# Loading a layer's projection weights by casting DMAs from GpSimd, with the norm weight moved from the weights to the activations

## The chip, the cores and the metric

The kernel runs on the 8 cores of one Trainium2 chip. Each core works alone on its own share: one of the 8 prompt sequences (2048 tokens) and 16 of the 128 sampled sequences (8 tokens each, 128 rows in all). The metric is the device time of the slowest core, in microseconds (us).

## What is computed

Two layers and a last norm. Layer 0 is gated linear attention, layer 1 a chunked gMLP. What bears on the change is the beginning of layer 0:

```python
def rmsnorm(x, g):
    y = xf * lax.rsqrt(jnp.mean(xf * xf, axis=-1, keepdims=True) + EPS)
    return (y * g).astype(x.dtype)
...
h = rmsnorm(x, norm_g[0])
proj = h @ w_in                      # 1024 -> q 512, k 512, v 1024, gate 1024, a_low 16
q = q * (GLA_DK ** -0.5)
log_a = log_sigmoid(a_low @ w_a_up + b_a_up) / 16
...
out = (rmsnorm(o, g_onorm) * silu(gate)) @ w_out
```

The norm weight g belongs to the 1024 inputs, and the scale of q is a constant (DK is 128). Both can be multiplied into the columns or rows of the weights, into h, or, for the scale, into the factor exp(cum) by which q is multiplied in the chunked recurrence.

## The kernel before, in words

**Tiling.** The 128 sampled rows are tile 0, the prompt's 2048 tokens are tiles 1 to 16 (NT = 17). A tile is kept turned, features on partitions: x and h are [128, 8, 128], eight blocks of 128 features by 128 tokens. All 17 tiles go through layer 0 (the GLA part), then all through layer 1. There is no compiler's scheduler: each engine has a list of calls written out by hand, with semaphores between them, and executes it in order.

**Weights of layer 0 (W_A).** They lie in HBM in float32 as 32 pieces of [128, 1024] (512 KB), four to a block of 512 columns, in the order `WA_ORDER`: v0, v1, q, k, gate 0, gate 1, and two blocks of w_out. Before, SP loads each piece (`load_wA`, L822) to one of 7 staging buffers, and an engine casts it to bfloat16 at its final place and multiplies it by the norm weight, for q also by the scale (`cast_A`: L1588 on POOL for every even piece, L908 on ACT for pieces 1, 5, 9 and so on, L1178 on DVE for 3, 7, 11 and so on). Piece i cannot be loaded before piece i - 7 is cast. The load order is written out at L840 to L859: x0, two pieces, x1, two pieces, x2, x3, the constants, then the rest.

**The prologue.** PE begins with tiles 0 to 3 together, weight block by weight block, so that it can work while the weights come in: v0 of four tiles, v1 of four, q, k, gate 0, gate 1. PE waits for a block only at its first use (`weights_A`). `gla_v` and `gla_g` are products with 512 columns (`rows`, L421), `gla_q`, `gla_k` and `gla_out` have 128 columns (`columns`, L427). Between them stand the transposes that prepare the second layer's spatial matrix (`setup_ws`, L449 to L456), which need small copies by DVE (L1208).

**The way to h.** For each tile ACT squares x (`h_square`, L923), DVE or POOL adds the squares in three steps (`h_sum`, L1218, L1596), PE sums over the partitions (`h_rsum`, L473 or L465), ACT makes 1/rms (`h_rs`, L929, L931), and DVE scales x into h (`h_scale`): one multiplication for the whole tile in layer 0 (L1235), eight `scalar_tensor_tensor` that also take in the norm weight in layer 1 (L1231). Then PE makes a_low (L481), DVE copies it (`gla_alow`, L1244), PE makes the gate logits (L490), ACT its softplus (L937, L939), DVE the running sum (`gla_scan`, L1253), POOL a difference (`gla_dif`, L1608), ACT the exponentials (L945 to L964).

**Small constants.** ACT issues three transfers first: `vecs` (the norm weights), `w_alow` and `waug_rows` (17 rows of 2 KB, L1066). DVE waits for each of them in `cast_alow` and `init` (L1183, L1188), which stand ahead of the first `h_scale` in DVE's list.

**Behind the prologue.** Tiles 4 to 16 go through layer 0 in a loop. In eight of its stages two sample states each are loaded, updated and stored (`sample_state` on DVE, L1342). POOL casts the state (`gla_Sbf`, L1615). The weights of layer 1 are loaded there by POOL with casting DMAs (`load_wB`, L1619), straight from float32 in HBM to bfloat16 at their place. PSUM's eight banks are handed out in a ring (`fresh`): PE waits for a bank until its last user has emptied it.

Of the kernel before, what the change touches and what calls it, by code (L numbers as in the profile page):

```python
# [6 lines left out]
F32 = mybir.dt.float32  # L7
# [60 lines left out]
def build(NTP=16):  # L68
# [45 lines left out]
    ngq = pa.alloc([8], F32)  # L114
# [157 lines left out]
    GON8, DUMMY, ONE_AP, EPS_AP = sm(0, 8), sm(8), sm(9), sm(10)  # L272
    SSQ4, LNV4, RS4 = [sm(12, 4), sm(16, 4)], [sm(20, 4), sm(24, 4)], [sm(28, 4), sm(32, 4)]
# [15 lines left out]
    wA_in = [sem("wA_in%d" % i) for i in range(NSA)]  # L289
    wB_in = [sem("wB_in%d" % i) for i in range(8)]  # L290
# [92 lines left out]
    def wA_stage(i):  # L383
        return wstage[i % NSA].rearrange("p (k n) -> p k n", k=2)

    def wA_scale(i):
        b, kp = WA_ORDER[i // 4], i % 4
        return (ngq if b == 0 else vecT if b < 6 else GON8)[:, 2 * kp:2 * kp + 2]
# [5 lines left out]
    def casted_A(i):  # L394

        n = i // 4
        return [(castA_pool, 2 * n + 1), (castA_act, n + 1), (castA_pool, 2 * n + 2), (castA_dve, n + 1)][i % 4]
# [20 lines left out]
    def _(pe):  # L418
# [39 lines left out]
        def h_rsum(i):  # L458
            ps = fresh(pe, "rs", i)
            if i == 0:  # L460
                pe.wait_ge(init_pool, 6)
# [64 lines left out]
        def gla_kdec(t):  # L526
            fresh(pe, "kr", t)
            pe.wait_ge(kd_dve, t + 1)
            if t == 0:
                pe.wait_ge(init_dve, 5)  # L530
# [273 lines left out]
    def _(sp):  # L804
# [17 lines left out]
        def load_wA(i):  # L822
            if i >= NSA:
                sp.wait_ge(*casted_A(i - NSA))
            sp.dma_start(out=wstage[i % NSA], in_=wA_d[WA_ORDER[i // 4] * 4 + i % 4]).then_inc(wA_in[i % NSA], 16)

        def load_S(bq):
            if bq < NSB:
                sp.wait_ge(castA_dve, 8)
                sp.wait_ge(castA_pool, 16)  # L830
                sp.wait_ge(castA_act, 8)
# [9 lines left out]
        load_wA(0)  # L841
        load_wA(1)
        load_x(1)
        load_wA(2)
        load_wA(3)
# [54 lines left out]
    def _(act):  # L900
        def cast_A(i):
            act.wait_ge(wA_in[i % NSA], 16 * (i // NSA + 1))
            if i == 1:
                act.wait_ge(vec_in, 16)
            elif i == 9:
                act.wait_ge(init_dve, 3)
# [34 lines left out]
        def gla_expq(t):  # L941
# [3 lines left out]
            act.activation(out=flat(ecT), in_=cum_buf(t), func=AF.Exp, scale=-1.0 / 16).then_inc(eq_act, 1)  # L945
# [125 lines left out]
        cast_A(1)  # L1071
# [8 lines left out]
        cast_A(5)  # L1080
# [8 lines left out]
        cast_A(9)  # L1089
# [6 lines left out]
        cast_A(13)  # L1096
# [4 lines left out]
        cast_A(17)  # L1101
        gla_expk(3)
        h_rs(4)
        cast_A(21)
# [70 lines left out]
    def _(dve):  # L1175
        def cast_A(i):
            dve.wait_ge(wA_in[i % NSA], 16 * (i // NSA + 1))
# [3 lines left out]
        def cast_alow():  # L1181
            dve.wait_ge(alow_in, 16)
            dve.tensor_tensor(out=w_alow[:, :, :], in0=alow_st.rearrange("p (k n) -> p k n", k=8),  # L1183
                              in1=vecT[:, 0:8].unsqueeze(2).to_broadcast([128, 8, 16]), op=ALU.mult).then_inc(alow_w, 1)

        def init():
# [7 lines left out]
            dve.wait_ge(init_dve, 3)  # L1194

        def init_ident():
            dve.wait_ge(init_pool, 6)
# [23 lines left out]
        def h_scale(i):  # L1221
# [541 lines left out]
```

## Time and profile before

| | us |
|---|---|
| median of 3 runs | 635.87 |
| lowest, highest | 635.65, 636.61 |
| the profiled execution | 633.83 |
| its span, slowest core (core 3) | 632.3 |
| span of the fastest core | 626.4 |
| PE busy | 592.0 (94%) |
| DVE busy | 422.6 (67%) |
| ACT busy | 350.9 (56%) |
| POOL busy | 263.9 (42%) |

The span goes from a core's first to its last instruction. Busy time is the time in which an engine had at least one instruction under way; matmuls are pipelined and their ends modelled. The granted clock is the share of TensorE's full clock that the chip let it have, 1.00 or 0.50 at any moment (2.4 or 1.2 GHz). The engines are PE (TensorE), DVE (VectorE), ACT (ScalarE), POOL (GpSimd) and SP, which here only issues DMAs. PEld is PE's loading of weights. An arrow names what ended an engine's idle time.

### The profile page before, as it was taken

How to read it: one execution, taken by the hardware profiler on the slowest of the kernel's cores; microseconds unless marked ns; L12 is line 12 of the kernel's file. 1: busy time of each engine (PE TensorE's matmuls, PEld its weight loads, DVE VectorE, ACT ScalarE, POOL GpSimd, SP SyncE). 2: the span in 40 equal slices, each digit the busy share in tenths (PEclk: the TensorE clock that was granted, in tenths of full speed). 3: DMA queues.
4: the chain of work that ended last, by engine and by line, in shares of the span. 5: the costliest groups of instructions: out<-in, count | busy, mean ns of one | idle time of the engine just before them, and what ended most of it. 6: DMA issues, size and time to landing. Idle time of an engine off the chain costs nothing.

```text
span 632.3 us, 20226 instructions; the slowest of 8 cores (626.4 to 632.3 us)
## 1 busy us (share of the span) xinstructions
PE 592.0 (94%) x7370; PEld 465.7 (74%) x7370; DVE 422.6 (67%) x887; ACT 350.9 (56%) x704; POOL 263.9 (42%) x300
## 2 busy tenths in 40 slices
PE   1889988999999999999999899999999999999984
PEld 1538546777667777778777788888888888888874
DVE  3664847677766677574666887777777777777753
ACT  3563566568766667763667525555555555555441
POOL 3442933133132333243555135555555555555440
PEclk9988999999999999999999899999999999999997
DMA  8974644555777676276468930022222222220001
GB/s 237 328 256 153 194 166 183 174 173 153 216 197 211 158 178 162 84 151 151 63 132 208 269 135 3 35 69 73 74 76 77 96 68 80 72 68 36 36 35 67
DMA packets 33714, 83.73 MB, mean 132 GB/s; under 512 B 11329, under 2 KB 11969, under 8 KB 33618
## 3 DMA queue, kind: packets, MB, share of 16 engines
q1 hardware_dynamic: 20256, 71.84, 34.4%
q0 software_dynamic: 4608, 8.39, 8.8%
q10 hardware_dynamic: 8754, 2.22, 2.9%
q8 instruction: 61, 1.00, 0.6%
q14 instruction: 35, 0.29, 0.1%
HBM read 61.99 MB, written 26.74 MB: 140 GB/s over the span
## 4 chain that ended last, share of the span: by engine, by line
PE 87%; DVE 6%; issue 3%; ACT 2%; DMA 1%; POOLq 0%; DVEq 0%; POOL 0%; ACTq 0%
PE ps L427 47%; PE ps L421 26%; PE ps L481 1%; PE ps L579 1%; PE ps L543 1%; PE ps L473 1%; PE ps L644 1%; PE ps L433 1%; PE ps L546 1%; DMA main<-x 1%; PE ps L553 1%; PE ps L523 1%; PE ps L586 1%; DVE main L1428 1%; PE ps L490 1%
## 5 line engine op out<-in xcount | busy, mean ns | idle before, releaser
L427 PE MATMUL ps<-main 128*128 128x128 bf16 x5440 | 316.7, 220 | 9.0 <-DVE main L1324 3.5
L427 PEld LDWEIGHTS ps<-main 128*128 128x128 bf16 x5440 | 309.1, 98 | 13.0 <-issue 9.9
L421 PE MATMUL ps<-main 128*128 128x512 bf16 x816 | 191.3, 385 | 0.5 <-DVE main L1178 0.4
L421 PEld LDWEIGHTS ps<-main 128*128 128x128 bf16 x816 | 78.7, 99 | 85.5 <-issue 5.8
L1596 POOL TENSOR_TENSOR main<-main 128x512 f32<-128x512 f32 (+2 forms) x90 | 75.1, 835 | 63.3 <-ACT main L923 54.7
L1634 POOL TENSOR_TENSOR main<-main 128x512 f32<-128x512 f32 (+2 forms) x48 | 39.3, 820 | 108.1 <-ACT main L1054 103.6
L971 ACT ACTIVATE main<-ps 128x512 bf16<-128x512 f32 x34 | 20.1, 595 | 80.7 <-PE ps L421 79.4
L1608 POOL TENSOR_TENSOR main<-main 128x512 f32<-128x512 f32 x17 | 18.6, 1094 | 97.3 <-DVE main L1253 86.5
L929 ACT ACTIVATE main<-ps,main 128x128 f32<-128x128 f32 x34 | 12.4, 365 | 78.9 <-PE ps L473 76.5
L1253 DVE TENSOR_TENSOR_SCAN main<-main 128x512 f32<-128x512 f32 x17 | 22.3, 1310 | 38.6 <-ACT main L939 38.6
L1414 DVE TENSOR_TENSOR main<-ps,main 128x512 f32<-128x512 f32 x34 | 23.4, 691 | 35.9 <-PE ps L427 35.9
L1626 POOL TENSOR_TENSOR main<-main 128x512 bf16<-128x512 f32 x34 | 42.4, 1269 | 7.0 <-DVE main L1404 7.0
L982 ACT ACT_TABLE_LOAD x32 | 41.1, 1283 | 3.2 <-POOL main L1565 2.7
L1054 ACT ACTIVATE main<-main 128x512 f32<-128x512 f32 x34 | 21.3, 627 | 38.6 <-DVE main L1419 38.6
L1615 POOL CAST main<-main 128x1024 bf16<-128x1024 f32 x15 | 24.5, 1634 | 42.7 <-DVE main L1307 35.4
L1588 POOL TENSOR_TENSOR main<-main 128x1024 bf16<-128x1024 f32 x16 | 33.7, 2109 | 17.4 <-DMA main<-w_gla 17.4
L1428 DVE SCALAR_TENSOR_TENSOR main<-main 128x128 f32<-128x128 f32 x136 | 37.1, 346 | 3.1 <-ACT main L1062 3.1
L1359 DVE BATCH_NORM_STATS2 main<-ps 128x6 f32<-128x512 f32 x34 | 23.8, 699 | 21.7 <-PE ps L421 21.7
L1231 DVE SCALAR_TENSOR_TENSOR main<-main 128x128 bf16<-128x128 f32 x136 | 37.8, 350 | 0.0
L923 ACT ACTIVATE main<-main 128x1024 f32<-128x1024 f32 x34 | 35.5, 1047 | 3.0 <-DMA main<-x 2.9
L1316 DVE SCALAR_TENSOR_TENSOR main<-ps,main 128x256 bf16<-128x256 f32 x64 | 26.5, 477 | 14.0 <-ACT main L998 13.9
L1332 DVE TENSOR_TENSOR main<-main,ps 128x512 f32<-128x512 f32 x32 | 21.9, 686 | 20.3 <-PE ps L427 20.2
(116 smaller groups left out, 757.7 us busy)
## 6 DMA issues: line engine op xcount, KB each, us to landing
main<-w_gla SPq DMA_DIRECT2D x32, 512.0 KB, 8.8
main<-x SPq DMA_DIRECT2D x17, 512.0 KB, 7.1
y<-main SPq DMA_DIRECT2D x17, 512.0 KB, 5.0
main<-st SPq DMA_DIRECT2D x16, 512.0 KB, 4.5
x_kept<-main SPq DMA_DIRECT2D x16, 512.0 KB, 5.3
sts<-main SPq DMA_DIRECT2D x16, 512.0 KB, 3.4
main<-w_cmlp POOLq DMA_DIRECT2D x32, 256.0 KB, 7.8
main<-x_kept SPq DMA_DIRECT2D x16, 512.0 KB, 4.3
```

The costliest lines, as they stand in the source:

```text
L421: done = pe.matmul(ps[:, 0:512], lhsT=hT[:, kt, :], rhs=w3[:, kt, :], start=(kt == 0), stop=(kt == 7))
L427: done = pe.matmul(ps[:, n * 128:(n + 1) * 128], lhsT=w3[:, kt, n * 128:(n + 1) * 128], rhs=hT[:, kt, :], start=(kt == 0), stop=(kt == 7))
L923: act.activation(out=sq_buf(i)[:, :], in_=flat(xH(i)), func=AF.Square).then_inc(sqh_act, 1)
L982: act.activation(out=DUMMY, in_=ONE_AP, func=AF.Exp).then_inc(dummy_act, 1)
L1231: done = dve.scalar_tensor_tensor(out=hT_buf(i)[:, k, :], in0=xH(i)[:, k, :], scalar=vecT[:, 8 + k:9 + k], in1=rsb[i % 2], op0=ALU.mult, o ...
L1316: dve.scalar_tensor_tensor(out=og[:, hsl(h)], in0=banks[bk("o", (t, h // 2))][:, (h % 2) * 256:(h % 2) * 256 + 256], scalar=RS4[t % 2][:, ...
L1428: done = dve.scalar_tensor_tensor(out=yo[p][:, k, :], in0=xB(t)[:, k, :], scalar=vecT[:, 26 + k:27 + k], in1=frsb[p], op0=ALU.mult, op1=AL ...
L1588: pool.tensor_tensor(out=wA_dst(i), in0=wA_stage(i), in1=wA_scale(i).unsqueeze(2).to_broadcast([128, 2, 512]), op=ALU.mult).then_inc(castA ...
L1596: pool.tensor_tensor(out=sqh[:, 0:n], in0=sqh[:, 0:n], in1=sqh[:, n:2 * n], op=ALU.add).then_inc(add_pool, 1)
L1615: pool.tensor_copy(out=flat(Sbf), in_=flat(Sst)).then_inc(Sbf_pool, 1)
L1626: pool.tensor_tensor(out=xhalf(zT[t % 2], j), in0=four(mz[:, half(j)]), in1=four(ubuf[t % 2][:, half(j)]), op=ALU.mult).then_inc(z_pool, 1)
L1634: pool.tensor_tensor(out=sqy[:, 0:n], in0=sqy[:, 0:n], in1=sqy[:, n:2 * n], op=ALU.add).then_inc(addy_pool, 1)
```

## The change

- The first six blocks (24 of the 32 pieces) are loaded by POOL, with DMAs that cast from float32 to bfloat16 on their way to the final place, and are no longer scaled. POOL issues 12 of them ahead of all its other work, 4 behind `gla_dif(0)` and 8 behind `gla_dif(1)`. PE waits for the four transfers of a block by a semaphore of its own.
- The 24 loads by SP and the 24 casts on POOL, ACT and DVE are gone. The eight pieces of w_out are loaded by SP and cast with their scale as before, at their old places in the three lists; SP waits for the k block before it loads them.
- The norm weight goes into `h_scale`, which in layer 0 becomes eight `scalar_tensor_tensor` as in layer 1. `cast_alow` becomes a copy.
- The scale of q becomes a bias, -0.5 ln 128, of the exponential by which q is multiplied; POOL sets it by one more memset.

The diff, cut to its core. The numbers of `init_pool` and `init_dve` that others wait for are shifted accordingly, the casts on ACT and DVE not shown (pieces 9, 13, 17, 21 and 11, 15, 23) go in the same way, and `load_wA`, `load_S`, `casted_A` and `cast_A` count from piece 24.

```diff
-    ngq = pa.alloc([8], F32)
...
+    LNQ = sm(11)
...
+    wAd_in = [sem("wAd_in%d" % i) for i in range(6)]
...
     def wA_stage(i):
-        return wstage[i % NSA].rearrange("p (k n) -> p k n", k=2)
+        return wstage[(i - 24) % NSA].rearrange("p (k n) -> p k n", k=2)
...
     @block.tensor
...
         def weights_A(b):
+            if b < 6:
+                pe.wait_ge(wAd_in[b], 64)
+                return
             for i in range(4 * b, 4 * b + 4):
                 pe.wait_ge(*casted_A(i))
...
     @block.sync
...
         load_x(0)
-        load_wA(0)
-        load_wA(1)
         load_x(1)
-        load_wA(2)
-        load_wA(3)
         load_x(2)
         load_x(3)
         sp.dma_start(out=cst[:, 0:NCD], in_=const_d).then_inc(cst_in, 16)
-        for i in range(4, 8):
-            load_wA(i)
         sp.dma_start(out=wsall[:, :, :], in_=cws_d.rearrange("g t s -> t g s")).then_inc(ws_in, 16)
-        for i in range(8, 12):
-            load_wA(i)
         load_x(4)
-        for i in range(12, 32):
+        sp.wait_ge(wAd_in[3], 64)
+        for i in range(24, 32):
             load_wA(i)
         load_x(5)
...
     @block.scalar
...
-            act.activation(out=flat(ecT), in_=cum_buf(t), func=AF.Exp, scale=-1.0 / 16).then_inc(eq_act, 1)
+            act.activation(out=flat(ecT), in_=cum_buf(t), func=AF.Exp, scale=-1.0 / 16, bias=LNQ).then_inc(eq_act, 1)
...
         h_rs(0)
-        cast_A(1)
         h_square(1)
...
         gla_softplus(1)
-        cast_A(5)
         gla_v(1, 0)
...
     @block.vector
...
         def cast_alow():
             dve.wait_ge(alow_in, 16)
-            dve.tensor_tensor(out=w_alow[:, :, :], in0=alow_st.rearrange("p (k n) -> p k n", k=8),
-                              in1=vecT[:, 0:8].unsqueeze(2).to_broadcast([128, 8, 16]), op=ALU.mult).then_inc(alow_w, 1)
+            dve.tensor_copy(out=w_alow[:, :, :], in_=alow_st.rearrange("p (k n) -> p k n", k=8)).then_inc(alow_w, 1)
...
-            dve.tensor_scalar(out=ngq[:, 0:8], in0=vecT[:, 0:8], scalar1=float(DK ** -0.5), scalar2=None,
-                              op0=ALU.mult).then_inc(init_dve, 1)
...
         def h_scale(i):
...
-            if i >= NT:
-                for k in range(8):
-                    done = dve.scalar_tensor_tensor(out=hT_buf(i)[:, k, :], in0=xH(i)[:, k, :], scalar=vecT[:, 8 + k:9 + k],
-                                                    in1=rsb[i % 2], op0=ALU.mult, op1=ALU.mult)
-                done.then_inc(hT_dve, 1)
-                return
-            dve.tensor_tensor(out=hT_buf(i), in0=xH(i), in1=rsb[i % 2].unsqueeze(1).to_broadcast([128, 8, 128]),
-                              op=ALU.mult).then_inc(hT_dve, 1)
+            c = 8 if i >= NT else 0
+            for k in range(8):
+                done = dve.scalar_tensor_tensor(out=hT_buf(i)[:, k, :], in0=xH(i)[:, k, :], scalar=vecT[:, c + k:c + k + 1],
+                                                in1=rsb[i % 2], op0=ALU.mult, op1=ALU.mult)
+            done.then_inc(hT_dve, 1)
...
         h_sum(1)
-        cast_A(3)
         h_scale(1)
...
         h_scale(3)
-        cast_A(7)
         gla_alow(3)
...
         gla_kdec(1)
-        cast_A(19)
         gla_kt(2)
...
     @block.gpsimd
...
+        pool.memset(LNQ, -0.5 * math.log(DK)).then_inc(init_pool, 1)
...
+        def fetch_wA(p):
+            for i in range(4 * p, 4 * p + 4):
+                pool.dma_start(out=wA_dst(i), in_=wA_d[WA_ORDER[p] * 4 + i % 4].rearrange("p (k n) -> p k n", k=2)).then_inc(wAd_in[p], 16)
+
...
-        cast_A(0)
-        cast_A(2)
+        fetch_wA(0)
+        fetch_wA(1)
+        fetch_wA(2)
         gla_dif(0)
-        cast_A(4)
-        cast_A(6)
-        cast_A(8)
+        fetch_wA(3)
         gla_dif(1)
-        cast_A(10)
-        cast_A(12)
+        fetch_wA(4)
+        fetch_wA(5)
         h_sum(4)
-        cast_A(14)
         gla_dif(2)
-        cast_A(16)
         gla_dif(3)
-        cast_A(18)
-        cast_A(20)
         gla_Sbf(1)
-        cast_A(22)
         cast_A(24)
```

## Rows read from the trace of the kernel before

**Rows 1.** The cores: span and mean granted clock of each.
```profile
core 3: 632.3 us, clock 0.985
...
core 5: 630.9 us, clock 0.986
core 6: 629.9 us, clock 0.988
```

**Rows 2.** Waits of PE from 100 to 350 us, core 3 (total, times, longest).
```profile
PE ps L427 <- DVE main L1324: 2.4, 2, 2.3
```

**Rows 3.** Busy time of PE, PEld, DVE, ACT, POOL, clock, DMA, GB/s: cores 3, 5, 6.
```profile
40.00:50.00 10.00, 8.18 (x26) 3.03 (x25) 4.53 (x12) 4.36 (x8) 2.15 (x4) 0.69 0.64 226
...
40.00:50.00 10.00, 9.12 (x28) 3.50 (x28) 3.41 (x12) 3.42 (x7) 3.49 (x4) 0.66 0.62 210
...
40.00:50.00 10.00, 8.62 (x64) 4.90 (x65) 4.71 (x15) 5.45 (x10) 3.70 (x4) 1.00 0.78 225
```

**Rows 4.** Timeline of PE, core 3, 0 to 60 us: start, length, what, idle before.
```profile
18.18 0.77 PE L473 MATMUL ps<-main 128*128 128x128 f32 x2 [2.12 <-DVE main L1218]
19.32 3.57 PE L421 MATMUL ps<-main 128*128 128x512 bf16 x8 [0.37 <-DVE main L1178]
...
25.93 1.90 PE L421 MATMUL ps<-main 128*128 128x512 bf16 x8
...
42.10 0.46 PE L456 MATMUL ps<-main 8*128 8x128 f32 x2 [1.82 <-DVE main L1208]
```

**Rows 5.** DMA queues from 346 to 348 us, core 3: packets, MB, share of 16 engines.
```profile
q0 software_dynamic: 109, 0.21, 57.1%
q1 hardware_dynamic: 91, 0.36, 48.5%
```

**Rows 6.** The casting transfers of the second layer's weights, and POOL's last memset.
```profile
L1619 POOL DMA_DIRECT2D main<-w_cmlp x32: 532/566/746, 177.2 to 343.2; - x32
...
DMA to landing us min/median/max: 4.2/7.8/16.8
...
2.90 0.21 POOL L1568 MEMSET main<- 128x64 f32 x1
```

**Rows 7.** Timeline of DVE, core 7, 0 to 24 us.
```profile
12.21 0.41 DVE L1188 CAST main<-main 17x512 bf16<-17x512 f32 x1 [1.94 <-DMA main<-waug_rows]
...
12.95 1.23 DVE L1235 TENSOR_TENSOR main<-main 128x1024 bf16<-128x1024 f32 x1 [0.17 <-DVE main L1192]
...
15.72 1.68 DVE L1218 TENSOR_TENSOR main<-main 128x512 f32<-128x512 f32 x3
```

**Rows 8.** DMA queues from 7.7 to 11 us, core 7.
```profile
q1 hardware_dynamic: 270, 0.98, 101.9%
q10 hardware_dynamic: 11, 0.02, 3.1%
```

**Rows 9.** Timelines of DVE and, last, PE in later stages, core 3.
```profile
131.70 1.65 DVE L1342 SCALAR_TENSOR_TENSOR main<-main,ps 128x256 f32<-128x256 f32 x4
...
340.23 2.96 DVE L1231 SCALAR_TENSOR_TENSOR main<-main 128x128 bf16<-128x128 f32 x8
...
573.68 2.18 DVE L1231 SCALAR_TENSOR_TENSOR main<-main 128x128 bf16<-128x128 f32 x8
...
133.58 5.52 PE L427 MATMUL ps<-main 128*128 128x128 bf16 x96
```

**Rows 10.** Timeline of DVE, core 3, 0 to 60 us.
```profile
33.20 2.06 DVE L1178 TENSOR_TENSOR main<-main 128x1024 bf16<-128x1024 f32 x1
...
35.38 2.71 DVE L1253 TENSOR_TENSOR_SCAN main<-main 128x512 f32<-128x512 f32 x1
```

**Rows 11.** Timeline of PE, core 3, 60 to 105 us.
```profile
68.98 0.38 PE L523 MATMUL ps<-main 128*128 128x128 bf16 x4 [0.40 <-DVE main L1268]
...
73.03 0.60 PE L553 MATMUL ps<-main 128*128 128x256 bf16 x4 [0.84 <-DVE main L1272]
```

**Rows 12.** Timeline of DVE, core 3, 60 to 105 us.
```profile
66.91 1.22 DVE L1178 TENSOR_TENSOR main<-main 128x1024 bf16<-128x1024 f32 x1
```

More of the change, by code:

```diff
@@ L1 @@
+import math
 import numpy as np
@@ L383, in wA_stage @@
     def wA_stage(i):
-        return wstage[i % NSA].rearrange("p (k n) -> p k n", k=2)
+        return wstage[(i - 24) % NSA].rearrange("p (k n) -> p k n", k=2)
     def wA_scale(i):
-        b, kp = WA_ORDER[i // 4], i % 4
-        return (ngq if b == 0 else vecT if b < 6 else GON8)[:, 2 * kp:2 * kp + 2]
+        kp = i % 4
+        return GON8[:, 2 * kp:2 * kp + 2]
     def wB_dst(i):
@@ L394, in casted_A @@
     def casted_A(i):
-        n = i // 4
+        n = (i - 24) // 4
         return [(castA_pool, 2 * n + 1), (castA_act, n + 1), (castA_pool, 2 * n + 2), (castA_dve, n + 1)][i % 4]
@@ L460, in h_rsum @@
             if i == 0:
-                pe.wait_ge(init_pool, 6)
+                pe.wait_ge(init_pool, 7)
             if i in (2, 3):
@@ L529, in gla_kdec @@
             if t == 0:
-                pe.wait_ge(init_dve, 5)
+                pe.wait_ge(init_dve, 4)
             transposes(banks_bf[bk("kr", t)], flat(kdT), 4).then_inc(kr_pe, 1)
@@ L822, in load_wA @@
         def load_wA(i):
-            if i >= NSA:
+            n = i - 24
+            if n >= NSA:
                 sp.wait_ge(*casted_A(i - NSA))
-            sp.dma_start(out=wstage[i % NSA], in_=wA_d[WA_ORDER[i // 4] * 4 + i % 4]).then_inc(wA_in[i % NSA], 16)
+            sp.dma_start(out=wstage[n % NSA], in_=wA_d[WA_ORDER[i // 4] * 4 + i % 4]).then_inc(wA_in[n % NSA], 16)
         def load_S(bq):
             if bq < NSB:
-                sp.wait_ge(castA_dve, 8)
-                sp.wait_ge(castA_pool, 16)
-                sp.wait_ge(castA_act, 8)
+                sp.wait_ge(castA_dve, 2)
+                sp.wait_ge(castA_pool, 4)
+                sp.wait_ge(castA_act, 2)
             else:
@@ L901, in cast_A @@
         def cast_A(i):
[L902 to L906, printed above, removed]
+            act.wait_ge(wA_in[(i - 24) % NSA], 16 * ((i - 24) // NSA + 1))
+            if i == 25:
+                act.wait_ge(init_dve, 2)
             for k in range(2):
@@ L1088, in _ @@
         gla_softplus(3)
-        cast_A(9)
         gla_v(0, 1)
@@ L1095, in _ @@
         gla_v(3, 1)
-        cast_A(13)
         gla_expq(1)
@@ L1100, in _ @@
         gla_expk(2)
-        cast_A(17)
         gla_expk(3)
         h_rs(4)
-        cast_A(21)
         gla_gate(0, 0)
@@ L1176, in cast_A @@
         def cast_A(i):
-            dve.wait_ge(wA_in[i % NSA], 16 * (i // NSA + 1))
+            dve.wait_ge(wA_in[(i - 24) % NSA], 16 * ((i - 24) // NSA + 1))
             dve.tensor_tensor(out=wA_dst(i), in0=wA_stage(i), in1=wA_scale(i).unsqueeze(2).to_broadcast([128, 2, 512]),
@@ L1189, in init @@
             dve.wait_ge(vec_in, 16)
-            dve.tensor_scalar(out=ngq[:, 0:8], in0=vecT[:, 0:8], scalar1=float(DK ** -0.5), scalar2=None,
-                              op0=ALU.mult).then_inc(init_dve, 1)
             dve.tensor_copy(out=GON8.rearrange("p (a b) -> p a b", b=2),
                             in_=vecT[:, 16:18].unsqueeze(1).to_broadcast([128, 4, 2])).then_inc(init_dve, 1)
-            dve.wait_ge(init_dve, 3)
+            dve.wait_ge(init_dve, 2)
         def init_ident():
-            dve.wait_ge(init_pool, 6)
+            dve.wait_ge(init_pool, 7)
             dve.tensor_scalar(out=ones_bf[:, :], in0=onesD, scalar1=float(D), scalar2=None, op0=ALU.mult).then_inc(init_dve, 1)
@@ L1240, in gla_alow @@
             if t < 2:
-                dve.wait_ge(init_pool, 4)
+                dve.wait_ge(init_pool, 5)
             else:
@@ L1248, in gla_scan @@
             if t == 0:
-                dve.wait_ge(init_pool, 10)
+                dve.wait_ge(init_pool, 11)
             if t >= NPRO:
@@ L1451, in _ @@
         setup_ws(0)
-        cast_A(11)
         setup_ws(1)
@@ L1457, in _ @@
         gla_qt(1)
-        cast_A(15)
         gla_qt(2)
@@ L1472, in _ @@
         gla_kt(3)
-        cast_A(23)
         gla_S(2)
@@ L1563, in _ @@
         pool.memset(scan_p, 1.0).then_inc(init_pool, 1)
-        pool.wait_ge(init_pool, 7)
+        pool.wait_ge(init_pool, 8)
         pool.memset(four(scan_p)[:, :, 0:1], 0.0).then_inc(init_pool, 1)
         pool.memset(scan_s, 1.0).then_inc(init_pool, 1)
-        pool.wait_ge(init_pool, 9)
+        pool.wait_ge(init_pool, 10)
         pool.memset(scan_s.rearrange("p (a b) -> p a b", b=8)[:, :, 0:1], 0.0).then_inc(init_pool, 1)
@@ L1574, in mlp_lnr @@
             else:
-                pool.wait_ge(init_pool, 5)
+                pool.wait_ge(init_pool, 6)
             if t >= 2:
@@ L1582, in cast_A @@
         def cast_A(i):
-            pool.wait_ge(wA_in[i % NSA], 16 * (i // NSA + 1))
-            if i == 0:
-                pool.wait_ge(vec_in, 16)
-            elif i == 8:
-                pool.wait_ge(init_dve, 3)
+            pool.wait_ge(wA_in[(i - 24) % NSA], 16 * ((i - 24) // NSA + 1))
+            if i == 24:
+                pool.wait_ge(init_dve, 2)
             pool.tensor_tensor(out=wA_dst(i), in0=wA_stage(i), in1=wA_scale(i).unsqueeze(2).to_broadcast([128, 2, 512]),
```

## The prediction

> **What bounds the kernel now.** I read the cores first: core 3 is the slowest with a span of 632.3 us, cores 5 and 6 have 630.9 and 629.9 [rows 1]. The profiled execution took 633.83, 1.5 more for what lies around the span, and the median of the three runs, 635.87, is 2.0 above that. The sums below are made against the span, and the difference that comes out is taken off the median.
>
> Then the waits of PE. From 100 to 350 us the costliest one is 2.4 us, two waits in the first microseconds of that stretch [rows 2]: behind the prologue the kernel is PE's own work, and nothing that SP, ACT or DVE saves there shortens it. The change can pay only in the first 105 us, where the first layer's weights come in.
>
> There the reader is to see three things. From 40 to 50 us core 3 was granted 0.69 of PE's clock and core 5 0.66, while core 6 had all of it [rows 3]. PE's first large product starts at 19.32, 0.37 after PE was free, released by VectorE's cast of a weight block (L1178), and its eight matmuls take 3.57 where the eight at 25.93 take 1.90: PE comes slow out of a long idle stretch. And at 42.10 ends a wait of 1.82 for a small copy (L1208) [rows 4].
>
> **Bytes.** A casting transfer reads the same 512 KB as the plain one. In 2 us, 109 packets of the casting queue took 57.1% of 16 engines, 168 ns each, and the 91 plain ones beside them 48.5%, 171 ns each [rows 5]. So the 24 casting transfers move no faster than the 24 plain ones they replace. What goes is engine work in the prologue: six casts of DVE, six of ACT (two instructions each) and twelve of POOL. Issuing costs POOL 566 ns each [rows 6], 6.8 for the first twelve, done by 10 us, while its first computing waits for the first scan, later than the first product. The 24 issues leave SP, which now sends x0 to x4 and the constants back to back and then waits for the k block ahead of w_out's blocks.
>
> **The queues it is moved beside.** The last of POOL's memsets ends at 3.11 [rows 6], and one is added, so the first issue is at 3.2. The quickest such transfer landed 4.2 after its issue [rows 6]; less 1.7 for its own bytes, its data flows from about 5.7. From then on three queues feed the 16 engines, and rows 5 show casting and plain packets taking turns about one for one. In core 7 DVE stood 1.94 until waug_rows had landed at 12.21 [rows 7], a 34 KB transfer that ACT issues behind vecs and w_alow. In the 3.3 us from 7.7 its queue got 11 packets beside 270 plain ones [rows 8], one per 0.30 us: each waits its turn behind plain packets. A third queue puts one more packet of 0.17 into each turn. With the 17 rows of this transfer and the last of w_alow, some 18 turns, that is 3.0 us. The ends are 0 (the turns do not go that way) and 6.5 (all the time from 5.7 to 12.2 doubles); I take 3.0, as rows 5 and 8 both show turns. The Trainium skill says the same (DMA: Bandwidth & Descriptors, section SWDGE vs HWDGE vs iDMA): the software and hardware kinds feed different internal queues of an engine, which takes them round robin. By that rule 3.0 stands; by one in which a queue has engines of its own it would be 0. The trace agrees with the rule.
>
> **The start, step by step**, with core 7's intervals. waug lands at 15.2. Scaling of h begins 0.74 later (12.21 to 12.95) [rows 7]: 15.9. It is now eight instructions: 2.18 where the tile scaling of the MLP layer has DVE to itself, 2.96 where POOL works beside it [rows 9], for one instruction of 1.23 [rows 7]. So it ends at 18.1. From there to the sum of squares of the next tile it is 1.54 (14.18 to 15.72), the sum takes 1.7 [rows 7], and PE comes to its product 1.14 after the sum's own matmul starts (18.18 to 19.32) [rows 4], 0.2 behind DVE: 22.6. That is 3.3 later than 19.32 in core 3.
>
> Are v's blocks there? With turns shared, four casting blocks come beside x1, x2, x3 and the 2 KB rows of the constants: 7.5 blocks. 270 packets in 3.3 us [rows 8] is 1.6 for a block of 128; I take 1.8, as the very first blocks run beside small packets. 5.7 + 13.5 = 19.2, landed near 20, so 2.6 early.
>
> From the first product to the end of the wait on L1208 it was 22.8, of which 1.82 idle. On DVE the cast at 33.20 (2.06) goes, and the scan that took 2.71 beside POOL's cast takes 1.2 [rows 10]. That puts the copy 3.5 earlier, ahead of PE, so the 1.82 goes and some 0.2 of smaller waits with it: 20.8, and PE is at 43.4, 1.3 late. Then come waits of 0.40 and 0.84 [rows 11]. The cast at 66.91 (1.22) [rows 12] stands ahead of both on DVE, and goes: 1.2 back. Start and k stage together: 0.1 slower.
>
> Later weights come in time. From 20 on, v's second part and q are eight blocks, of which one or two share with SP's rest: 15 us at 1.7 to 1.8, q near 35. k is four more, near 42. The two gates then share with w_out, 3.4 a block: 56 and 69. PE is past 73.03 [rows 11] for all but the first gate product. The casts of w_out keep their places, and so do the sample states loaded behind them. The memset, the bias of the exp, the alow cast turned into a copy and the dropped scaling of the norm weight are each 0.1 to 2 us on an engine that stands waiting for waug_rows: 0. Without that cover the copy alone would give back time, never cost it.
>
> **The steady part.** Each of 13 more tiles of h takes DVE up to 2.96, beside POOL's cast of the state, for 1.22: at most 1.75 more. Behind it stands the update of the sample state at 131.70; its first half frees the bank that PE wants for the out product, 1.9 into the run of matmuls that begins at 133.58 [rows 9]. It is free at 134.3 where PE comes at 135.4: 1.1 of cover are left. Cost 0; with the cover gone each such stage pays the excess, up to 0.6.
>
> **The clock.** 10 us at 0.69 lose 3.1 in core 3. The fall stands right behind the 1.82 of waiting [rows 3, 4]. With that wait gone I expect it to go in cores 3 and 5, which come to 629.2 and below. The slowest is then core 6, 629.9 and 0.1 on it, 630.0: 2.3 less than now. 635.87 - 2.3 = 633.6.
>
> **Rivals.**
> - The clock falls anyhow, or elsewhere; chance 0.22. For it: PE idles longer at the start than now, and of the three slowest cores only two show the fall, so it hangs on small shifts. Then the start and the k stage alone count, 0.1 to 0.4: 636.1.
> - The constants are not slowed; chance 0.14. For it: core 3 itself never stood for waug_rows, so there is a little room. Against: rows 5 and 8. All of the start is 3 us sooner: 630.5.
> - Slower: v's four casting blocks are later than 22.6, and PE stands at its first product; chance 0.17. It decides from there on, 1 us for 1 us. For it: the slowest landing of such a transfer was 16.8 after its issue [rows 6], which from the fourth issue at 4.9 is 21.7, and here twelve of them share with SP's burst on all cores at once. At 25.7 it is 3.1 more, the clock as now: 639.0.
> - DVE's cover is not there; chance 0.05: 0.6 in 8 stages, 5 more, 640.5. Against: the 1.1 of rows 9. The Trainium skill has another way to a loss of DVE's making (SBUF — State Buffer, section Who interferes with whom): a VectorE copy in a two-port mode locks GpSimd out, whose descriptors then wait. The 32 issues of the trace took 532 to 746 ns [rows 6], so no issue stood for more than 0.2.
> - The forecast, 633.6: 0.42.
>
> **How the numbers follow.** 0.2% is 1.27 us, about what a measurement of this kernel can tell from no change. Faster by more: 0.36 of the forecast, 0.02 of the first rival, the second's 0.14: 0.52. Within: 0.05, 0.17 and 0.02 of the third: 0.24. Slower: 0.24. The range 630.2 to 638.8 leaves out the lower end of the second rival, half of the third and the fourth. The likeliest case alone has 632 to 635.
>
> **What would show it.** In the changed profile: DVE's cast of waug_rows waits until about 15; h is scaled by eight instructions of 0.34; the first 512-wide product is at 22 to 23 and not released by a weight; PE has no wait on L1208's copy near 43, none at 69 and 73, none from 105 on; the granted clock from 40 to 50 is 1.00 in the slowest core. I am wrong if PE waits for w_gla, if waug_rows lands at 12 as before, or if DVE releases PE in the sample stages.

## The result, and the profile after

The changed kernel took 647.92 us (median of four runs, 646.77 to 653.41) where the kernel before took 636.24 (median of four as well). One of the four, 653.41, fell in a slower state in which the cores of one die show a lower granted clock and take longer; ratios and intervals here use the other runs alone. The ratio is 1.0178, 95% interval 1.0159 to 1.0198: it is slower by 11.3 us (647.53 without the 653.41). Forecast were 633.6 and a range up to 638.8.

The cores of the changed kernel, span and mean granted clock of each:

```profile
core 0: 643.0 us, clock 0.984
...
core 2: 634.1 us, clock 0.993
...
core 4: 634.5 us, clock 0.989
...
core 6: 646.8 us, clock 0.976
```

Core by core it is 4.7 to 16.9 us more than before (the slowest of before stand in [rows 1]), so it is no matter of one core's clock. The start, on which the prediction spent most of its words, went the way that was forecast, with smaller steps. DVE and then PE of core 6, timelines (start, length, what, idle before and its releaser):

```profile
13.93 0.41 DVE L1178 CAST main<-main 17x512 bf16<-17x512 f32 x1 [4.31 <-DMA main<-waug_rows]
...
14.60 2.19 DVE L1219 SCALAR_TENSOR_TENSOR main<-main 128x128 bf16<-128x128 f32 x8 [0.17 <-DVE main L1180]
```

```profile
21.36 3.57 PE L423 MATMUL ps<-main 128*128 128x512 bf16 x8 [0.52 <-DMA main<-w_gla]
...
42.06 0.48 PE L461 MATMUL ps<-main 8*128 8x128 f32 x2
```

The constants land at 13.4 to 15.3 in the eight cores where they landed at 11.7 to 12.6; the first product starts at 21.3 to 22.0 for 18.7 to 19.3, 2.0 to 3.1 later core by core; the wait of 1.82 at 42.10 [rows 4] is gone. The fall of the clock at 40 to 50 us, which [rows 3] show in cores 3 and 5, is gone as well. Cores 3 and 5 after (busy time of PE, PEld, DVE, ACT, POOL, then granted clock, DMA share and GB/s):

```profile
40.00:50.00 10.00, 10.00 (x69) 5.22 (x69) 3.89 (x14) 4.07 (x7) 2.44 (x3) 1.00 1.04 172
...
40.00:50.00 10.00, 10.00 (x52) 4.37 (x51) 4.14 (x14) 5.09 (x8) 1.98 (x2) 1.00 1.05 170
```

Core 6 had the whole clock there before and after. It has it less in two other windows, where it was granted 0.88 and 1.00 before; in the first of them cores 0, 3 and 7, which had 1.00 before, are at 0.84, 0.87 and 0.70 now:

```profile
90.00:100.00 10.00, 9.06 (x97) 8.35 (x94) 4.76 (x9) 5.04 (x14) 4.49 (x5) 0.66 0.65 206
212.00:222.00 10.00, 6.25 (x84) 6.00 (x82) 4.45 (x10) 2.42 (x5) 3.03 (x4) 0.83 0.67 209
```

Most of the loss is behind the prologue. DVE copies the low-rank product once a stage (L1244 before, L1229 after, 16x128), and the intervals between these copies are the stage lengths. Before they are the same in every core to 0.1:

| stages | before | after, cores 0 / 2 / 6 |
|---|---|---|
| 5 to 8 | 19.0 each | 19.1, one of 19.4 |
| 9 | 19.5 | 26.3 / 19.6 / 24.5 |
| 10 to 12 | 18.6, 19.0, 19.3 | 19.1, 19.1 to 19.3, 19.3 |
| 13 | 22.1 | 23.8 / 23.8 / 25.5 |
| 14, 15 | 17.6 each | 17.9 each |

Stage n goes from the copy of tile n to that of tile n + 1. Core 6, the slowest after, lost 16.9 against itself: 3.4 up to the copy of tile 5 (121.41 for 118.05), of which 3.1 lie behind the copy of tile 4, where the clock fell; 4.9 in stage 9, 3.4 in stage 13, 1.8 in the others, 3.4 behind them. About half of the 16.9 is clock, as an estimate: 0.024 of 646.8 us are 15.5, 0.012 of the 629.9 before are 7.6. Some of it stands at the new waits: in core 6 PE waits until 216.5 and until 294.0, and the clock falls at 216.3 and 294.8. Before, PE had no wait over 0.4 between 122 and 335 us in any core.

**Stage 9.** DVE of core 0 in the stage ahead of it; L1219 is the scaling of h and L1327 the update of a sample state:

```profile
186.10 2.96 DVE L1219 SCALAR_TENSOR_TENSOR main<-main 128x128 bf16<-128x128 f32 x8
188.98 1.64 DVE L1327 SCALAR_TENSOR_TENSOR main<-main,ps 128x256 f32<-128x256 f32 x4
190.55 0.68 DVE L1246 TENSOR_TENSOR main<-ps,main 128x512 bf16<-128x512 f32 x1
191.15 1.64 DVE L1327 SCALAR_TENSOR_TENSOR main<-main,ps 128x256 f32<-128x256 f32 x4
```

The first update ends at 190.6, and SP's queue in core 0 shows its store and what follows (sts is a state stored, st one loaded into the place of a stored one, x the next tile):

```profile
190.70 0.34 SPq L844 DMA_DIRECT2D sts<-main  x1
194.89 0.33 SPq L840 DMA_DIRECT2D main<-st  x1
195.31 0.38 SPq L844 DMA_DIRECT2D sts<-main  x1
204.19 0.33 SPq L840 DMA_DIRECT2D main<-st  x1
204.61 0.38 SPq L817 DMA_DIRECT2D x_kept<-main  x1
205.09 0.62 SPq L813 DMA_DIRECT2D main<-x  x1
```

The same six of the kernel before, core 0:

```profile
187.76 0.34 SPq L838 DMA_DIRECT2D sts<-main  x1
190.64 0.33 SPq L834 DMA_DIRECT2D main<-st  x1
191.07 1.01 SPq L838 DMA_DIRECT2D sts<-main  x1
197.12 0.33 SPq L834 DMA_DIRECT2D main<-st  x1
197.54 0.39 SPq L812 DMA_DIRECT2D x_kept<-main  x1
198.01 0.38 SPq L808 DMA_DIRECT2D main<-x  x1
```

Each load waits for the landing of a store. The first store is 2.9 later, of which 1.7 is the longer scaling; the second lands 8.9 after its issue instead of 6.1, with POOL's casting load issued half a microsecond ahead of it (194.8) and not, as before, 2.4 behind it (193.5); so the last three transfers go out 7.1 later. There stands ACT's transpose of og by DMA, ACT and then PE of core 0:

```profile
204.43 1.26 ACTq L1001 DMA_TRANSPOSE main<-main  x1
...
216.88 1.06 ACT L920 ACTIVATE main<-main 128x1024 f32<-128x1024 f32 x1 [7.00 <-DMA main<-x]
```

```profile
215.22 5.79 PE L429 MATMUL ps<-main 128*128 128x128 bf16 x64 [4.99 <-DMA main<-main]
```

The eight transposes of this core, issue to landing (least, median, longest), after:

```profile
DMA to landing us min/median/max: 3.1/4.1/10.7
```

Before, the longest of this core was 4.8, and 5.3 in any core. The one at 204.43, with three transfers of 512 KB issued in the same microsecond, took 10.7, and PE stood 4.99 for it. The clock fell behind that: this core was granted 0.66 of it from 212 to 222 us. The stall goes with the transpose from core to core: in stage 9 it took 4.3, 6.1, 7.1, 7.8, 8.6, 9.2, 9.4 and 10.7 us in cores 4, 2, 7, 1, 5, 3, 6 and 0, and the stage 19.1, 19.6, 20.6, 23.0, 22.1, 25.5, 24.5 and 26.3.

**Stage 13.** DVE and PE of core 0; here og is turned by PE, and DVE copies the result (L1309, L1313):

```profile
288.96 2.96 DVE L1219 SCALAR_TENSOR_TENSOR main<-main 128x128 bf16<-128x128 f32 x8
291.84 0.68 DVE L1309 COPY main<-ps 128x1024 bf16<-128x1024 bf16 x1
292.44 0.67 DVE L1313 COPY main<-ps 128x1024 bf16<-128x1024 bf16 x1
```

```profile
293.26 9.09 PE L429 MATMUL ps<-main 128*128 128x128 bf16 x160 [2.11 <-DVE main L1313]
```

PE had turned og by 289.4; the copies stood behind the scaling. The same place before, DVE and PE of core 0:

```profile
280.39 1.22 DVE L1235 TENSOR_TENSOR main<-main 128x1024 bf16<-128x1024 f32 x1
281.52 0.69 DVE L1324 COPY main<-ps 128x1024 bf16<-128x1024 bf16 x1
282.12 0.68 DVE L1328 COPY main<-ps 128x1024 bf16<-128x1024 bf16 x1
```

```profile
282.95 9.09 PE L427 MATMUL ps<-main 128*128 128x128 bf16 x160 [0.37 <-DVE main L1328]
```

The wait grew from 0.37 to 2.11, by 1.74, which is what the scaling grew by (2.96 for 1.22). It is 2.1 in all eight cores.

**Theories.** A: the eight instructions for one on DVE are the loss, through what stands behind them. B: the casting DMAs and the later start are. C: the bias of the exponential is. Later a fourth place came up, a wait of PE near 346 us.

### The profile page after: what moved, and what is told of

Its sections match the earlier page's. It is cut to its first block, busy times and chain, and to the rows that moved or that the text cites. A ratio compares the mean times of both kernels' runs of the same rounds, so it can differ in the third digit from the quotient of the medians.

```text
span 646.8 us, 20212 instructions; the slowest of 8 cores (634.1 to 646.8 us)
## 1 busy us (share of the span) xinstructions
PE 595.8 (92%) x7334; PEld 473.7 (73%) x7370; DVE 430.6 (67%) x999; ACT 346.1 (54%) x692; POOL 243.5 (38%) x313
## 4 chain that ended last, share of the span: by engine, by line
PE 78%; DVE 6%; issue 5%; ACT 4%; DMA 4%; POOL 1%; POOLq 0%; DVEq 0%; ACTq 0%
PE ps L429 45%; PE ps L423 21%; DMA main<-w_gla 2%; DVE main L1219 2%; ACT main L989 2%; DMA main<-main 1%; PE ps L486 1%; DVE main L1292 1%; PE ps L649 1%; DVE main L1301 1%; PE ps L584 1%; PE ps L435 1%; PE ps L478 1%; PE ps L548 1%; PE ps L528 1%
## 5 line engine op out<-in xcount | busy, mean ns | idle before, releaser
L429 PE MATMUL ps<-main 128*128 128x128 bf16 x5440 | 325.1, 223 | 17.2 <-DVE main L1309 4.0
L429 PEld LDWEIGHTS ps<-main 128*128 128x128 bf16 x5440 | 316.8, 100 | 21.8 <-issue 18.8
L423 PE MATMUL ps<-main 128*128 128x512 bf16 x781 | 181.6, 382 | 2.7 <-DMA main<-w_gla 0.5
L423 PEld LDWEIGHTS ps<-main 128*128 128x128 bf16 x816 | 78.4, 98 | 84.0 <-issue 3.3
L1219 DVE SCALAR_TENSOR_TENSOR main<-main 128x128 bf16<-128x128 f32 x272 | 84.0, 379 | 9.7 <-PE ps L423 5.1
L1586 POOL TENSOR_TENSOR main<-main 128x512 f32<-128x512 f32 x17 | 17.6, 1037 | 118.1 <-DVE main L1238 105.8
L1238 DVE TENSOR_TENSOR_SCAN main<-main 128x512 f32<-128x512 f32 x17 | 20.8, 1222 | 40.2 <-ACT main L936 40.2
L1399 DVE TENSOR_TENSOR main<-ps,main 128x512 f32<-128x512 f32 x34 | 23.4, 691 | 35.9 <-PE ps L429 35.9
L1051 ACT ACTIVATE main<-main 128x512 f32<-128x512 f32 x34 | 21.3, 627 | 37.4 <-DVE main L1404 37.2
L1593 POOL CAST main<-main 128x1024 bf16<-128x1024 f32 x15 | 17.8, 1189 | 55.7 <-DVE main L1292 37.1
L1317 DVE TENSOR_TENSOR main<-main,ps 128x512 f32<-128x512 f32 x32 | 21.8, 683 | 23.4 <-PE ps L429 23.4
L1404 DVE TENSOR_TENSOR main<-main,ps 128x512 f32<-128x512 f32 x34 | 23.2, 683 | 13.9 <-PE ps L429 13.9
```

The costliest lines, as they stand in the source:

```text
L423: done = pe.matmul(ps[:, 0:512], lhsT=hT[:, kt, :], rhs=w3[:, kt, :], start=(kt == 0), stop=(kt == 7))
L429: done = pe.matmul(ps[:, n * 128:(n + 1) * 128], lhsT=w3[:, kt, n * 128:(n + 1) * 128], rhs=hT[:, kt, :], start=(kt == 0), stop=(kt == 7))
L1399: dve.tensor_tensor(out=ubuf[t % 2][:, half(j)], in0=banks[bk("u", (t, j))][:, 0:512], in1=sg1[t % 2][:, half(j)], op=ALU.mult).then_inc(u ...
```

## The experiments

All ratios are to the kernel before, timed on the same chip, with 95% intervals.

**1. The changed kernel without the eight instructions.** Leaves out the first layer's norm weight.

```diff
-            c = 8 if i >= NT else 0
-            for k in range(8):
...
+            dve.tensor_tensor(out=hT_buf(i), in0=xH(i), in1=rsb[i % 2].unsqueeze(1).to_broadcast([128, 8, 128]),
+                              op=ALU.mult).then_inc(hT_dve, 1)
```

> The changed kernel with the scaling of h in the first layer as one tensor_tensor again, as before the change (so that layer's norm weight is left out). Theory A, the eight scaled instructions are the main cost (2.19 to 2.96 us for one of 1.22, which delays the state blocks' updates and stores until their loads meet the transpose of og by DMA at 204 us, and later delays DVE's copy of ogT): 637 to 640, the stages after alow(9) back at 19.1, no wait of PE at 215 us over 0.5. Theory B, the casting DMAs and the later start are the main cost: 645 or more, with PE's wait at 215 still there. Theory C, the bias of the exponential is the main cost (0.1 us a stage, and what it delays): 645 or more as well, with stages of 19.07 to 19.1.

637.17 us, ratio 0.9989 (0.9969 to 1.0008). Stage 9 is 19.1 and stages 13 to 15 are 22.1, 17.6, 17.6 in all eight cores. The whole loss goes with the eight instructions; B and C fall as main causes.

**2. The kernel before with the eight instructions.** The opposite edit in the kernel before; the norm weight is applied twice in the first layer.

> The kernel before the change with the scaling of h in the first layer as eight scalar_tensor_tensor (that layer's norm weight is applied twice). Theory A: slower by the larger part of the change's 12 us, 643 to 648, and the stores of the state blocks 3 to 4 us later, so that the load of the x tiles and the transpose of og go out together at 204 us and PE waits 2 us or more at about 214. Theory B or C: within 1.5 us of the kernel before, 636 to 637.5.

647.21 us, 1.0161 (1.0127 to 1.0194), without one casting DMA more. Stage 13 is 23.9 to 25.5, stages 9 and 10 together 38.2 to 40.1 us for 38.2. The transfers collided less than expected: PE waits 1.1 to 1.8 for a transpose, in five cores. But the prologue, where DVE still casts, lost 0.4 to 8.7 us: the copy of tile 5 in cores 0, 2, 3 and 6 is at 124.8, 123.2, 121.2 and 126.0 for 118.2, 116.2, 120.8 and 118.1. So theory A's total was met, with less of it in stage 9 and more in the prologue.

**3. The kernel before with the bias alone.** The scale is taken out of the cast of q's weights (not shown) and put into the bias.

```diff
-            act.activation(out=flat(ecT), in_=cum_buf(t), func=AF.Exp, scale=-1.0 / 16)
+            act.activation(out=flat(ecT), in_=cum_buf(t), func=AF.Exp, scale=-1.0 / 16, bias=LNQ)
```

> The kernel before the change with q's scale moved from the weight into the bias of the exponential. If the bias costs 0.1 us a stage and nothing else: +1.2, 637 to 638, expq 0.71 for 0.61 us. Theory C, that it sets off more: 640 or more. If the 0.1 was hidden: within 0.3 of the kernel before.

638.06 us, 1.0003 (0.9982 to 1.0023): nothing that the timing can tell. Stages 5 to 11 do go from 19.0 to 19.1. ACT's exp in the changed kernel (busy, mean ns):

```profile
L942 ACT ACTIVATE main<-main 128x512 f32<-128x512 f32 x17 | 12.1, 709 | 5.6 <-DVE main L1246 5.6
```

Before it was 617 ns. In core 0 of this run stages 5 to 11 are 0.09 longer each and the later ones are not: 0.7 us, inside the interval.

**4. The casting DMAs alone**: the first edit, and no bias. Leaves out the norm weight and q's scale.

> The changed kernel with one tensor_tensor for the scaling of h and no bias in the exponential (norm weight and q's scale are left out of the first layer): the casting DMAs alone. Theory A with 0.1 us a stage for the bias: 635 to 638, the start +1.0 and the clock's fall at 40 to 50 us gone. Theory B: 645 or more. What this kernel and the one with the bias differ by is the price of the bias, expected 1.2.

636.65 us, 0.9982 (0.9959 to 1.0004). The casting DMAs cost nothing and give at most 0.4%.

**5. Only the order on DVE changed**, nothing left out.

```diff
-            h_scale(s + 1)
             if not by_dma(s - 1):
                 gla_ogT(s - 1)
...
                 sample_state(2 * (s - S0))
+            h_scale(s + 1)
             gla_qt(s)
```

> The changed kernel with nothing left out, but in VectorE's order of each stage the scaling of h stands behind the copy of ogT and the first state block's update instead of ahead of them. Theory A (what the eight scaled instructions cost is what stands behind them on VectorE): the first store of a stage goes out 2.9 us earlier than in the changed kernel, the stages after alow(12) are 22.1, 17.6 and 17.6 again (2.4 us back), PE's wait at 215 us is under 1 us, and the time is that of the changed kernel with one tensor_tensor, 636 to 640. If the busy time itself of VectorE were the bound (theory B for this run): 645 or more whatever the order.

639.06 us, 1.0026 (1.0003 to 1.0049): 1.5% of the 1.8 are back with the same instructions on the same engine. Stage 9 is 19.1 in all eight cores, stage 13 21.6 to 22.4, the last two 17.6. SP's queue in core 0 around the same place:

```profile
190.01 0.34 SPq L844 DMA_DIRECT2D sts<-main  x1
193.15 0.33 SPq L840 DMA_DIRECT2D main<-st  x1
194.27 0.34 SPq L844 DMA_DIRECT2D sts<-main  x1
198.55 0.33 SPq L840 DMA_DIRECT2D main<-st  x1
```

The last load goes out 8 us ahead of the transpose (206.37 here) instead of with it, and no transpose of this core takes over 5.5. DVE's busy time is no bound; its order is. The 0.4% by which this run lies above experiment 1 is not explained by the stages; in its profile PE waits 2.5 to 3.2 us near 348 in four cores with no releaser (experiments 9 to 12), where in that of experiment 1 it waited 1.6 at most.

**6. The eight instructions for tiles up to 12 only.** Leaves out the norm weight of tiles 13 to 15.

> The changed kernel with the eight scaled instructions for the tiles up to 12 and one tensor_tensor for 13 to 15 (their norm weight left out). Two separate mechanisms: the stages after alow(12) come back to 22.1, 17.6 and 17.6 (2.4 us less), while the stall of stage 9 stays at 2 to 7 us by core, 644 to 646. If the late stages were only a consequence of the stall in stage 9, they stay 23.8 and 17.9.

643.89 us, 1.0099 (1.0067 to 1.0131). Stages 13 to 15 are 21.8, 17.6 and 17.6 in every core (stage 12 is 0.4 longer), while stage 9 is 19.1 to 27.6 by core. So the two mechanisms are separate, and the late stages are nearly half of the loss.

**7. The x transfers held back from the transpose in stage 9.**

```diff
                     store_S(bq)
+                    if bq == 9:
+                        sp.wait_ge(ogT_in, 80)
```

> The changed kernel, nothing left out; SyncE holds the load of state block 13 and the x transfers behind it until the transpose of og in stage 9 has landed. If PE's wait at 215 us is the transpose slowed by the three transfers issued with it: it lands 3 to 4 us after its issue, stage 9 is 19.1 to 20 in all cores, and the time falls by 5 to 7 to 641 to 643, with the stages after alow(12) still 23.8 and 17.9. If something else holds PE (the output product waits for another thing, or the chain of stores is late as a whole): stage 9 or the one behind it still 22 to 26, 645 or more.

651.92 us, 1.0235 (1.0191 to 1.0278): the time was expected 10 lower. Stage 9 is 19.1 in all cores, as expected, but the delay goes on along the chain of stores and loads, and the stall comes in stage 10, of 23.4 to 27.8. PE of core 2:

```profile
236.33 3.89 PE L429 MATMUL ps<-main 128*128 128x128 bf16 x35 [4.80 <-DMA main<-main]
```

The transpose of 225.73 there met the load of 226.15 and the x transfers of 226.57 and 227.17. Where SP's burst goes, the stall goes: the transposes of stage 9, with the burst held back, take 3.1 to 5.2 us, those of stage 10, with the burst beside them, 7.6 to 10.5. The outcome is the one expected for a chain of stores that is late as a whole, and that lateness is the other half of the cause: it is what brings the burst to the transpose. So it is shown that the burst slows the transpose, and that a wait put into SP's queue is no cure.

**8. Without POOL's casting loads in stages 8 to 11.**

```diff
-            if 8 <= s < 12:
-                load_wB(s - 8)
+            if s == 12:
+                for i in range(4):
+                    load_wB(i)
```

> The changed kernel, nothing left out; POOL's four casting loads of the next layer's weights that stand one in each of stages 8 to 11 go out together in stage 12. If the stall of stage 9 needs that load (the second store of stage 8 landed 8.9 us after its issue beside it, the transpose's neighbours then go out at 204 us): stage 9 is 19.1 to 20 in all cores, the stages after alow(12) stay 23.8 and 17.9, and the time falls by 5 to 7, to 641 to 643. If the late store by itself is enough: 20 to 26 in stage 9 again, 645 to 649. After the run with the x transfers held back, in which the stall moved to stage 10, a stall in stage 10 or 11 is possible as well.

644.46 us, 1.0109 (1.0078 to 1.0141). Stage 9 is 19.1 to 23.2, with under 20.3 in six cores, for up to 26.3; stage 13 is still 23.9 to 25.5. The load makes the collision worse by some 3 us in the worst cores but isn't needed for it. The result lies between the two expectations.

**9. A version to beat both**: the order of experiment 5, waug_rows first on ACT's queue and its copy behind the first scaling of h, constants held until the first v block is in, and q's scale in the norm weight of the out projection instead of the bias. It computes the whole reference.

```diff
-            act.activation(out=LNV4[p], in_=SSQ4[p], func=AF.Ln, scale=1.0 / DV, bias=EPS_AP).then_inc(rs4_act, 1)
+            act.activation(out=LNV4[p], in_=SSQ4[p], func=AF.Ln, scale=1.0 / (DV * DK), bias=EPS_AP).then_inc(rs4_act, 1)
...
-            dve.tensor_copy(out=GON8.rearrange("p (a b) -> p a b", b=2),
-                            in_=vecT[:, 16:18].unsqueeze(1).to_broadcast([128, 4, 2])).then_inc(init_dve, 1)
+            dve.tensor_scalar(out=GON8.rearrange("p (a b) -> p a b", b=2),
+                              in0=vecT[:, 16:18].unsqueeze(1).to_broadcast([128, 4, 2]), scalar1=float(DK ** -0.5),
+                              scalar2=None, op0=ALU.mult).then_inc(init_dve, 1)
...
+        sp.wait_ge(wAd_in[0], 64)
         sp.dma_start(out=cst[:, 0:NCD], in_=const_d)
```

> A version that computes the whole reference: the changed kernel with the new order on VectorE; waug_rows first on ScalarE's queue and its copy behind the scaling of tile 0; constants, spatial weights and x(4) issued once the first v block has landed; q's scale in the out projection's weight (its norm weight times DK to the -0.5, the root mean square taken over DV times DK) instead of the bias of the exponential. Expected from the parts: new order as the changed kernel with one tensor_tensor, no bias -1.1, first 512-wide product at 18 to 20 instead of 21.4 us (-2): 631 to 635, 0.5% faster than the kernel before. If the v block lands no earlier without the other loads: 634 to 637.

636.63 us, 0.9987 (0.9966 to 1.0009), above what was expected. The early part did what it should: first product at 18.75 in core 2, stages of 19.0. But cores 1, 3, 5 and 6 wait 2.8 to 3.6 near 346, with no releaser.

**10. The last four casting loads later**, behind the first layer norm's scalars instead of at 340 us (`load_wB(28..31)` moved behind `mlp_lnr(0)`), in that version and in the kernel before.

> The version with the new order, the earlier start and q's scale in the out projection, and POOL's last four casting loads (tiles 28 to 31 of the next layer) behind the first layer norm's scalars instead of at 340 us. In several cores of that version PE waited 2.8 to 3.6 us at 346 us for nothing but its own instructions while the DMA engines were full. If that wait comes of the full engines: it is under 1 us in all cores and the time is 632 to 635, 0.3 to 0.6% under the kernel before. If not, or if the clock alone sets the slowest core: 635 to 637.

> The kernel before the change with the same four loads behind the first layer norm's scalars. Says whether a gain of the run beside it is the change's or that of the later loads: within 0.2% of the kernel before if PE's wait for instructions seldom sets its slowest core, 633 to 635 if it does.

636.02 us, 0.9978 (0.9958 to 0.9998), and 637.46 us, 0.9995 (0.9975 to 1.0014). The wait stays; PE of core 7 in the first of the two:

```profile
346.87 2.42 PE L429 MATMUL ps<-main 128*128 128x128 bf16 x21 [3.33 <-issue]
```

"Issue" is time in which PE waited for nothing that the profile shows, in the middle of a run of matmuls whose operands were there.

**11. The last eight later** (`load_wB(24..31)`).

> The version before it (last four casting loads at 358 us) with the four loads of 335 us moved there as well, so that nothing but the layer norm's gains and biases is read between 335 and 350 us. In three cores of that version PE still waited 2.5 to 3.3 us at 346 us for its own instructions, with the DMA engines 0.8 busy. If full engines make that wait: it goes in all cores, and the time is 632 to 635. If the loads of the gains and biases at 336 us make it: it stays at 2 to 3 us in some cores, 635 to 637. If the eight loads are now too late for the y product at about 390 us: a wait of PE for w_cmlp there, 637 or more.

632.04 us, 0.9896 (0.9865 to 0.9926). The wait is in none of the eight cores. From 340 to 350 us, core 7 of the version of experiment 10, and then of this one (columns as above):

```profile
340.00:350.00 10.00, 6.67 (x94) 6.45 (x92) 4.26 (x10) 2.25 (x3) 2.44 (x3) 0.83 0.84 177
```

```profile
340.00:350.00 10.00, 10.00 (x126) 7.97 (x124) 6.39 (x14) 4.25 (x12) 2.45 (x3) 1.00 0.29 79
```

PE's idle time and the clock's fall both go when the DMA engines are 0.29 busy instead of 0.84.

**12. What of this is the change's own**: the eight loads late in the kernel before, in the changed kernel, and in the changed kernel with the new order.

> The kernel before the change with POOL's last eight casting loads behind the first layer norm's scalars. If PE's wait for instructions is a cost of both kernels alike: 632 to 634, as the fastest version, and the casting DMAs at the start are then worth nothing. If it costs the kernel before less, since its profiled run had it in two cores of eight and never over 1.5 us: 634 to 636.

> The changed kernel with the same eight loads late. Theory A, that the order on VectorE (stage 9 and the late stages) is the loss: 643 to 646, stages of 20 to 26 and 23.8 still there, 1.2 to 1.7% over the kernel before with the same loads late. If the wait for instructions was a large part of the loss: 638 to 641.

> The changed kernel with the new order on VectorE and the same eight loads late, with the start and the bias of the exponential as the change has them. 634 to 636: the earlier start and q's scale in the out projection are the 2 to 3 us to the fastest version (632.0). If those two are worth nothing: 632 to 633.

634.06 us, 0.9949 (0.9930 to 0.9968); 644.06 us, 1.0112 (1.0079 to 1.0145); 634.55 us, 0.9955 (0.9939 to 0.9971). The wait is gone in all cores of all three. The later loads give the kernel before 0.5%. How much of that is the wait stays open, as its profiled execution had the wait in two cores only, of 1.0 and 1.5 us, neither of them the slowest. The changed kernel without it is still over the kernel before without it, by 1.6% by the ratios and by 1.3% by the medians of the runs that the ratios use, so the order on DVE is the change's loss. With the order mended the change is worth nothing, 0.9955 against 0.9949. The fastest version is 0.4% faster than this last one by the medians and 0.6% by the ratios, timed on different chips; what sets it apart is its start and q's scale at no cost, and the two were not tried apart.

## Why the prediction was wrong, point by point

- **The start: right in its mechanism, with errors that partly cancel.** Landing of waug_rows forecast 15.2, 3.0 later than before; found 13.4 to 15.3, 1.5 to 3.2 later. First product forecast 22.6, found 21.3 to 22.0. From there to the product behind the small copy forecast 20.8, found 20.7 in core 6, with the wait gone. PE waits for w_gla, which the prediction named as a sign of being wrong, but only 0.3 to 1.0 and in four cores. The 1.2 of the k stage did not come back: of its two waits [rows 11] the first is gone and the second is 1.52 for 0.83 in core 2 (at 69.49). So that core's low-rank product of tile 5 is 1.0 late (116.42 for 115.45) where 0.1 was forecast; in the five cores that had no fall of the clock at the start before, that of tile 4 is 0.1 to 1.0 late.
- **The clock at 40 to 50 us: right that it would stop falling there, wrong in what it was worth.** Core 3 is at the product of tile 4 by 82.12 where it was there at 86.08. But the clock falls at 89 to 90 in cores 0, 3, 6 and 7 instead, where before it fell only in core 6, and at the new waits at 212 and 295. So the -2.3 of the sum never came. This was the first rival (0.22). Experiment 4, the casting DMAs alone, has the fall near 90 too, in two cores, and near 101 in two more.
- **"The steady part. Cost 0": the step that failed.** It priced the longer scaling (1.75, measured 1.74) and then looked for who waits for DVE behind it, and found PE's bank, with 1.1 of cover. That held: PE never stood for that bank. But two others stand behind the same instruction: SP's store of the state, whose landing lets the next load go, whose issue sets when x is issued, which meets the transpose on the DMA engines; and in the stages from 13 on the copies of ogT, for which PE waits at once. The prediction follows the scaling into the sample stages and not into the last ones, and it leaves SP's queue out of them. In its place the runs showed waits of PE of up to 4.99 for the transpose in stage 9 and of 2.1 for the copy in stage 13. Its rival of DVE's making priced 0.6 in eight stages, 640.5, and had 0.05, but by the bank, which was not the way. Experiment 5 puts 1.5% of the 1.8% down to this place, and experiment 6 puts 0.8% down to the last stages.
- **The bias of the exp, costed at 0:** the cover named was the wait for waug_rows, which only the first tile has. It is 0.09 more on ACT for every tile; 0.7 us by the stage lengths, unseen in the time (experiment 3).
- **Casting transfers cost no more than plain ones:** borne out in the time, 0.9982 (0.9959 to 1.0004) for the loads alone without the casts on the engines.

## What to carry to other kernels

When an instruction on an engine grows, list everything queued behind it on that engine, in every kind of stage that the loop has, and follow each to its end, stores and the loads that wait for them included: an engine at 67% of the span can still lose 1.5% by its order. Before taking a faster version back, try the order: here moving one call gave back nearly all. And a transfer that moves by a few microseconds is safe only until it meets the one on which the bound engine waits.

## What the runs showed that was not expected

- A DMA transpose of og that took 3.1 to 5.3 us before took 10.7 beside three 512 KB transfers issued with it. The three took longer too: 6.0, 9.3 and, for the x tile, 11.7, where the same three took 5.7, 6.5 and 7.3 before. The Trainium skill (Advanced Engine Details and Errata, section X-Bar Transpose (TRN2)) calls such transposes as fast as regular DMAs; the trace does not contradict it, as the plain transfers beside this one were slow with it.
- PE stood up to 3.6 us in the middle of a run of matmuls with no releaser, always at the same instruction (21 of its run left in the versions with casting DMAs at the start), and in up to six cores of eight. With the eight loads gone from there it went in 32 cores of 32. That it waits for its own instructions, which come by DMA too (one to five packets of the instruction queues lie between 338 and 352 us in cores 0, 2, 4 and 7 of four runs), is argued and not shown. The Trainium skill (DMA: Bandwidth & Descriptors, section Queues, rings and completion order) has an engine take the queues' packets in turn, with a row for the runtime's refills; if the instruction packets are these, they take turns with the weights' packets. No run here shows that.
- Eight scalar_tensor_tensor take 2.96 in one place of DVE's stage and 2.18 when moved behind the first state update. What goes with it is POOL's cast of the state. It lies inside the scaling of 186.10 of the changed kernel's core 0, and inside all 12 of this core that take 2.96; in experiment 5 it is over when the scaling of that stage begins. POOL of the first, then POOL and DVE of the second:

```profile
186.37 1.23 POOL L1593 CAST main<-main 128x1024 bf16<-128x1024 f32 x1 [3.09 <-DVE main L1292]
```

```profile
188.32 1.04 POOL L1593 CAST main<-main 128x1024 bf16<-128x1024 f32 x1 [3.09 <-DVE main L1292]
...
189.85 2.18 DVE L1219 SCALAR_TENSOR_TENSOR main<-main 128x128 bf16<-128x128 f32 x8
```
